# Four residual buffers for the FFN's final sums, and the first unit's sums spread over more places of GpSimd's queue

### What is the reference?

```python
x = x + gate_m * rmsnorm(mix, p["g_post_mix"])
h = rmsnorm(x, p["g_pre_ffn"]) * (1.0 + scale_f) + shift_f
f = jnp.square(jax.nn.relu(h @ p["w_ff1"])) @ p["w_ff2"]   # 2048 -> 8192 -> 2048
x = x + gate_f * rmsnorm(f, p["g_post_ffn"])
```

### Which lines change?

The residual tiles have four buffers. The two new ones lie where `HTU[0]`, the transposed input of unit 0's FFN, was, and are loaded after the last `ff1` of unit 0. SyncE loads tiles 0 to 3 of a unit ahead; then, after the store of tile t is issued (t = 1 to 4), it waits until the store of tile t - 1 has landed and loads tile t + 3. GpSimd's first two sums of unit 0 stand one weight piece earlier, two follow behind the next piece, one behind `ff1(18, 0)`, and the last three behind `ff1(18, 1)`, where three stood behind `ff1(18, 1)` and three behind `ff2(17, 0)` before.

```diff
-    XF = RING2
+    XF = RING2 + [words(A_V + i * 2048, 2048) for i in range(2)]
...
+            if n == 0:
+                for t in range(2):
+                    sty = C("st_y_%d" % t, 16)
+                    e.wait_ge(sty.sem, sty["res", 14 + t])
...
+                p1 = C("ff1_pe")
+                e.wait_ge(p1.sem, p1["last", 15, 1])
+                for t in (2, 3):
+                    load_x1(e, n, t)
+            else:
+                for t in range(4):
+                    sty = C("st_y_%d" % t, 16)
+                    e.wait_ge(sty.sem, sty["fin", 0, 4 + t])
+                    load_x1(e, n, t)
             for t in range(8):
                 if (n, t) == (1, 7):
                     store_last(e)
                 else:
                     store_y(e, n, t)
-                if t + 2 < 8:
-                    sty = C("st_y_%d" % (t % 2), 16)
-                    e.wait_ge(sty.sem, sty["fin", n, t])
-                    load_x1(e, n, t + 2)
+                if 1 <= t < 5:
+                    sty = C("st_y_%d" % (t - 1), 16)
+                    e.wait_ge(sty.sem, sty["fin", n, t - 1])
+                    load_x1(e, n, t + 3)
...
-        behind = {("ff2", 16, 1): (0, 1), ("ff1", 18, 1): (2, 3, 4), ("ff2", 17, 0): (5, 6, 7)}
+        behind = {("ff2", 16, 0): (0, 1), ("ff2", 16, 1): (2, 3), ("ff1", 18, 0): (4,), ("ff1", 18, 1): (5, 6, 7)}
         for p in range(2, len(fsrc)):
             ff_load(e, p)
             for t in behind.get(fsrc[p][0], ()):
                 pool_fin(e, 0, t)
...
     def pool_fin(e, n, t):
-        done, dv, ld = C("ffn_pool"), C("ffn_dve"), C("ld_x_%d" % (t % 2), 16)
+        done, dv, ld = C("ffn_pool"), C("ffn_dve"), C("ld_x_%d" % (t % 4), 16)
         e.wait_ge(ld.sem, ld["fin", n, t])
         e.wait_ge(dv.sem, dv["fin", n, t])
-        done.inc(e.tensor_tensor(out=XF[t % 2][:, :], in0=XF[t % 2][:, :], in1=MO[t], op=ALU.add), ("y", n, t))
+        done.inc(e.tensor_tensor(out=XF[t % 4][:, :], in0=XF[t % 4][:, :], in1=MO[t], op=ALU.add), ("y", n, t))
```

More of the change, by code:

```diff
@@ L1642, in sp_back @@
                 C("ld_gf", 16).inc(e.dma_start(out=GF[:, :], in_=rows_d[1, 1].partition_broadcast(128)), 1)
-            for t in range(8):
-                if t < 2:
-                    sty = C("st_y_%d" % (t % 2), 16)
-                    e.wait_ge(sty.sem, sty["res", 14 + t] if n == 0 else sty["fin", 0, 6 + t])
-                    if n == 0 and t == 0:
+            if n == 0:
+                for t in range(2):
+                    sty = C("st_y_%d" % t, 16)
+                    e.wait_ge(sty.sem, sty["res", 14 + t])
+                    if t == 0:
                         e.wait_ge(ac.sem, ac["xn", 14])
-                    elif n == 0:
+                    else:
                         e.wait_ge(pe_.sem, pe_["tr", 14, 3])
                     load_x1(e, n, t)
-            if n == 0:
                 fa, sr = C("ffn_act"), C("st_rows", 16)
@@ L1662, in sp_back @@
                     store_y(e, n, t)
-                if t + 2 < 8:
-                    sty = C("st_y_%d" % (t % 2), 16)
-                    e.wait_ge(sty.sem, sty["fin", n, t])
-                    load_x1(e, n, t + 2)
-        for k in range(2):
+                if 1 <= t < 5:
+                    sty = C("st_y_%d" % (t - 1), 16)
+                    e.wait_ge(sty.sem, sty["fin", n, t - 1])
+                    load_x1(e, n, t + 3)
+        for k in range(4):
             sty = C("st_y_%d" % k, 16)
@@ L1676, in load_x1 @@
     def load_x1(e, n, t):
-        C("ld_x_%d" % (t % 2), 16).inc(e.dma_start(out=XF[t % 2][:, :], in_=xrows(y_out[n], t)), ("fin", n, t))
+        C("ld_x_%d" % (t % 4), 16).inc(e.dma_start(out=XF[t % 4][:, :], in_=xrows(y_out[n], t)), ("fin", n, t))
     def store_y(e, n, t):
-        po, sty = C("ffn_pool"), C("st_y_%d" % (t % 2), 16)
+        po, sty = C("ffn_pool"), C("st_y_%d" % (t % 4), 16)
         e.wait_ge(po.sem, po["y", n, t])
-        sty.inc(e.dma_start(out=xrows(y_out[n], t), in_=XF[t % 2][:, :]), ("fin", n, t))
+        sty.inc(e.dma_start(out=xrows(y_out[n], t), in_=XF[t % 4][:, :]), ("fin", n, t))
     def store_last(e):
-        po, dv, sty = C("ffn_pool"), C("ffn_dve"), C("st_y_1", 16)
+        po, dv, sty = C("ffn_pool"), C("ffn_dve"), C("st_y_3", 16)
         e.wait_ge(po.sem, po["y", 1, 7])
-        sty.inc(e.dma_start(out=xrows(y_out[1], 7)[:, 0:768], in_=XF[1][:, 0:768]))
+        sty.inc(e.dma_start(out=xrows(y_out[1], 7)[:, 0:768], in_=XF[3][:, 0:768]))
         e.wait_ge(dv.sem, dv["y7"])
-        sty.inc(e.dma_start(out=xrows(y_out[1], 7)[:, 768:2048], in_=XF[1][:, 768:2048]), ("fin", 1, 7))
+        sty.inc(e.dma_start(out=xrows(y_out[1], 7)[:, 768:2048], in_=XF[3][:, 768:2048]), ("fin", 1, 7))
     def pool_back(e):
@@ L1709, in pool_back @@
             pool_fin(e, 1, t)
-        ld, dv, done = C("ld_x_1", 16), C("ffn_dve"), C("ffn_pool")
+        ld, dv, done = C("ld_x_3", 16), C("ffn_dve"), C("ffn_pool")
         e.wait_ge(ld.sem, ld["fin", 1, 7])
         e.wait_ge(dv.sem, dv["fin", 1, 7, 0])
-        done.inc(e.tensor_tensor(out=XF[1][:, 0:768], in0=XF[1][:, 0:768], in1=MO[7][:, 0:768], op=ALU.add), ("y", 1, 7))
+        done.inc(e.tensor_tensor(out=XF[3][:, 0:768], in0=XF[3][:, 0:768], in1=MO[7][:, 0:768], op=ALU.add), ("y", 1, 7))
     def pool_fin(e, n, t):
-        done, dv, ld = C("ffn_pool"), C("ffn_dve"), C("ld_x_%d" % (t % 2), 16)
+        done, dv, ld = C("ffn_pool"), C("ffn_dve"), C("ld_x_%d" % (t % 4), 16)
         e.wait_ge(ld.sem, ld["fin", n, t])
         e.wait_ge(dv.sem, dv["fin", n, t])
-        done.inc(e.tensor_tensor(out=XF[t % 2][:, :], in0=XF[t % 2][:, :], in1=MO[t], op=ALU.add), ("y", n, t))
+        done.inc(e.tensor_tensor(out=XF[t % 4][:, :], in0=XF[t % 4][:, :], in1=MO[t], op=ALU.add), ("y", n, t))
     def pe_back(e):
@@ L2078, in dve_sums @@
             e.wait_ge(done.sem, done.n)
-            ld = C("ld_x_1", 16)
+            ld = C("ld_x_3", 16)
             e.wait_ge(ld.sem, ld["fin", 1, 7])
@@ L2084, in dve_sums @@
             e.wait_ge(done.sem, done.n)
-            done.inc(e.tensor_tensor(out=XF[1][:, 768:2048], in0=XF[1][:, 768:2048], in1=MO[7][:, 768:2048], op=ALU.add), "y7")
+            done.inc(e.tensor_tensor(out=XF[3][:, 768:2048], in0=XF[3][:, 768:2048], in1=MO[7][:, 768:2048], op=ALU.add), "y7")
     def dve_ms(e, G, t):
```

### What did one profiled run look like?

The page is one execution under the profiler, slowest core; times in us unless marked ns, Lnnn a source line. Parts: engine busy times, 40 slices in busy tenths (PEclk is TensorE's granted clock), DMA queues, the critical chain, the costliest instruction groups (busy, mean ns, idle before and its releaser), DMA issues.

```text
span 3082.1 us, 43861 instructions; the slowest of 8 cores (3043.0 to 3082.1 us)
## 1 busy us (share of the span) xinstructions
PE 2692.1 (87%) x14636; PEld 1305.8 (42%) x14892; DVE 1747.8 (57%) x2658; ACT 752.8 (24%) x1384; POOL 544.1 (18%) x465
## 2 busy tenths in 40 slices
PE   1544999888476999999999999999699999999996
PEld 1344544444232444444444444444244444444442
DVE  6745477799767666234545545446334544545447
ACT  1355333333255444311010010003111001010013
POOL 1111022365533222100000000000410000000004
PEclk9986999999788999999999999999799999999998
DMA  9997788777647333555565555444864444444445
GB/s 220 168 265 182 154 170 180 154 164 145 147 108 151 137 123 123 118 88 93 86 105 87 93 86 92 73 83 83 225 131 82 73 78 79 72 83 70 81 69 191
DMA packets 185687, 378.47 MB, mean 123 GB/s; under 512 B 20656, under 2 KB 60400, under 8 KB 173568
## 3 DMA queue, kind: packets, MB, share of 16 engines
q0 software_dynamic: 105200, 207.63, 41.2%
q1 hardware_dynamic: 80272, 168.02, 17.3%
HBM read 508.18 MB, written 75.04 MB: 189 GB/s over the span
## 4 chain that ended last, share of the span: by engine, by line
PE 70%; DMA 11%; DVE 8%; issue 4%; POOL 3%; ACT 3%; SPq 1%; POOLq 1%; DVEq 0%; ACTq 0%
PE PS L1808 28%; PE PS L1833 26%; DMA SB<-w_ada 4%; PE PS L1737 3%; PE PS L1064 3%; DMA rec<-SB 3%; PE PS L1075 2%; PE PS L1083 1%; PE PS L1852 1%; DMA ys<-SB 1%; POOL SB L1702 1%; PE PS L571 1%; DVE SB L1295 1%; POOL SB L1719 1%; DMA SB<-ys 1%
## 5 line engine op out<-in xcount | busy, mean ns | idle before, releaser
L1808 PE MATMUL PS<-SB 128*128 128x512 bf16 x4010 | 883.7, 379 | 5.6 <-ACT SB L1964 1.0
L1833 PE MATMUL PS<-SB 128*128 128x512 bf16 x3763 | 839.0, 382 | 38.8 <-ACT SB L1928 32.8
L2064 DVE TENSOR_TENSOR SB<-PS,SB 128x512 f32<-128x512 f32 x928 | 636.0, 690 | 148.8 <-DVE SB L2064 92.5
L2050 DVE TENSOR_TENSOR SB<-SB 128x512 bf16<-128x512 f32 x256 | 186.9, 731 | 793.1 <-ACT SB L1964 793.1
L1808 PEld LDWEIGHTS PS<-SB 128*128 128x128 bf16 x4096 | 399.7, 98 | 482.5 <-issue 1.5
L1833 PEld LDWEIGHTS PS<-SB 128*128 128x128 bf16 x3840 | 377.2, 98 | 495.7 <-issue 48.3
L1964 ACT ACTIVATE SB<-PS 128x512 f32<-128x512 f32 x256 | 152.5, 597 | 1217.4 <-PE PS L1808 1169.8
L1605 POOL DMA_DIRECT2D SB<-w_ff x128 | 95.0, 742 | 1489.7 <-PE PS L1833 761.9
L1737 PE MATMUL PS<-SB 128*128 128x512 bf16 x1001 | 223.9, 382 | 11.0 <-ACT SB L1509 7.2
L1737 PEld LDWEIGHTS PS<-SB 128*128 128x128 bf16 x1024 | 100.7, 98 | 130.0 <-issue 14.4
L1083 PE MATMUL PS<-SB 128*128 128x512 bf16 x492 | 120.0, 393 | 16.8 <-DVE SB L1319 12.2
(11 more groups left out here) (202 smaller groups left out, 2355.6 us busy)
## 6 DMA issues: line engine op xcount, KB each, us to landing
SB<-w_ff POOLq DMA_DIRECT2D x128, 1024.0 KB, 8.4
SB<-w_ada POOLq DMA_DIRECT2D x80, 512.0 KB, 10.6
SB<-xp SPq DMA_DIRECT2D x16, 1024.0 KB, 6.3
ys<-SB SPq DMA_DIRECT2D x16, 1024.0 KB, 5.7
yp<-SB SPq DMA_DIRECT2D x15, 1024.0 KB, 4.5
SB<-rec SPq DMA_DIRECT2D x32, 386.0 KB, 4.9
rec<-SB SPq DMA_DIRECT2D x16, 516.0 KB, 21.1
SB<-xs SPq DMA_DIRECT2D x8, 1024.0 KB, 44.2
```

The source lines that it names most:

```text
L1808: mm = e.matmul(PS[(G * 8 + i) % 4][:, :], lhsT=wv[:, k, (cc % 2) * 128:(cc % 2 + 1) * 128], rhs=HTU[u][k][:, th * 512:(th + 1) * 512], st ...
L1833: mm = e.matmul(PS[4 + n % 4][:, :], lhsT=AT[G % 2][:, cc, t * 128:(t + 1) * 128], rhs=wv[:, cc, (nb % 2) * 512:(nb % 2 + 1) * 512], start ...
L2050: done.inc(e.tensor_tensor(out=AT[G % 2][:, cc, th * 512:(th + 1) * 512], in0=R, in1=R, op=ALU.mult), ("sq", G, i))
L2064: done.inc(e.tensor_tensor(out=fsl, in0=PS[bank][:, :], in1=fsl, op=ALU.add), ("f", G, n))
```

### How fast was the old version?

| | |
|---|---|
| time, median of 3 runs | 3085.63 us (3075.92 to 3480.2) |
| profiled execution | 3083.66 us, span 3082.1 us on its slowest core (core 2); the other cores 3043.0 to 3080.0 us |
| PE busy | 2692.1 us (87%) |
| DVE busy | 1747.8 us (57%) |
| ACT busy | 752.8 us (24%) |
| POOL busy | 544.1 us (18%) |
| adds of the final sums, L1719 (POOL, 128x2048 f32) | 15, 4595 ns each |
| stores of 1 MB `ys<-SB`, issue to landing | 5.7 us, median |

### What happened to the run time?

Run time went down by 1.3%.

The kernel with the change takes 3042.86 us (median of 4 runs, 3036.63 to 3078.04) against 3083.71 us before, a ratio of 0.9869 with a 95% interval of [0.9833, 0.9906]: 40.9 us less by the medians, 29 to 51 us by the interval. The ratio leaves out executions in which one die ran at a lower granted clock; the medians without them are 3081.79 and 3039.27 us.

What follows compares the result with a forecast made beforehand. TensorE was taken to bound the FFN, except at the change of units and the end. From 3085.6 us, gains of 36 and 8 us gave 3042 us, with a range of 3029 to 3060.

Steps and rivals of the forecast that it cites:

- What bounds the stretch: At the change of units, ff2(16): TensorE waits 32.8 us for ScalarE's copies, these for GpSimd's adds, six adds for residual tiles.
- The clock: In ff2(16): 9 us of the 41.8 us lost are matmuls at half clock (0.59 granted) after the gaps.
- The gain there, 36 us: At the change of units, ff2(16): of 41.8 us lost, 6 us of stall are left and 36 us gained.
- 6 us of stall: In ff2(16) after the change: the stall left over, with TensorE wanting the last tile at about 2200, done near 2202.
- The turns of add and scaling: At the change of units: each tile costs one add, 4.6 us, plus one scaling, an estimated 2.3 us, not overlapping.
- The gain at the end, 8 us: At the kernel's end: 8 us gained from an earlier residual load and VectorE keeping closer to TensorE.
- The wait of 6.9 us: At the kernel's end: the last scaling waits 6.9 us for its residual, whose load now comes long before.
- VectorE's delay: At the kernel's end: VectorE, delayed by late adds, should keep closer to TensorE; counted within the 8 us.
- The sum: Whole kernel: 3085.6 us less 36 us at the change of units and 8 us at the end gives 3042 us.
- The strongest argument against: Around ff2(16): DMA engines, busy at 0.86, set the pace, adds end as late, time stays near 3080 us; no separate chance.
- some us: At the change of units: what loads of tiles 4 to 7 under a DMA share of 0.86 may add.

### Why was the prediction right?

The main cause of the gain of 40.9 us (3083.71 to 3042.86 us) is that the residual tiles' reloads no longer hold up the sums, at the change of units and at the end. Each reload had to wait for the store out of one of only two buffers; with the four buffers alone the kernel took 3047.5 us, a ratio of 0.9885 [0.9847, 0.9923] to the kernel before, and the longest step, `ff2(16)`, fell from 69.5 to 50.1 us. The order of GpSimd's queue took it on to 36.4 us. With earlier places for the sums, the stores leave earlier and so do the reloads behind them: the reload of tile 7 is issued 0.3 us after the step begins instead of 14.7 us, and it takes 16 us to land either way. The order's part is read from this step; the time of the whole kernel, 0.9885 with the buffers alone and 0.9869 [0.9833, 0.9906] with both, is too uncertain to show it.

- *What bounds the stretch.* The prediction read that TensorE waits for ScalarE's copies, these for GpSimd's adds, and six adds 38.3 us for residual tiles. It holds: after the change that wait is 4.4 us, and TensorE's 8.0 instead of 32.8 us.
- *The clock.* It counted 9 us for matmuls at half clock after the gaps. The granted clock over the step rose from 0.71 to 0.91. The loss is not a cost of its own; it shrank with the waits, to about 2.5 us (8.8 us lost in all, 6.2 us of them gaps, medians of eight cores).
- *The gain there, 36 us.* Measured 33.1 us. The term was 3 us too large: 6 us of stall were allowed, and 8.8 us (36.4 - 27.6) were left. The turns of add and scaling were right (predicted 6.9 us a tile, measured 7.1), and so was the stall as a wait: TensorE waited 6.2 us, the same on the four cores where no residual was late. What the allowance left out is the slower matmuls after the gap that remains, 56 in 13.7 us instead of 12.1 on such a core. That the wait itself came out at 6 us is partly luck: by the sum the last add would end 17.8 us into the step (2202 - 2184.2), and the rest was left for late loads. On those four cores it ended 21.2 us into the step, by the turns alone, which began later and took a little longer. The last tile's residual was late too on the other four cores, where the last add began up to 2.1 us later (18.5 instead of 16.4 us into the step).
- *The gain at the end, 8 us.* Measured 11.5 us, all of it due to the buffers (15.2 us with buffers alone, 27.6 us with the order alone, 26.4 us before). The wait of 6.9 us was read rightly. VectorE's delay was under-sized: about 1 us was counted for it, and it was 7.0 us, since each late add stood across the next scaling (4.80 us instead of 2.35) and pushed back the sums out of PSUM. 1.6 us were given back, for the last scaling now meets an add.
- *The sum* was 44 us, and the two stretches give 44.6 us: the two errors cancelled, so the closeness of the total to 3042 us is partly luck. So is part of the rest: the kernel before took 3083.71 us in all its runs and not the 3085.6 us that the sum starts from, and the whole time fell by 40.9 us.
- *The strongest argument against,* that the DMA engines and not the buffers set the pace, fell as the main cause. Over the step the engines moved 227 GB/s at a share of 0.82 before, and move 261 GB/s at a share of 1.03 now, so there was room. With the new order and still two buffers, the transfers could start early and the step took 53.4 us all the same. But it is a real second effect, which the prediction put at "some us". With four buffers in the old order the share was 1.01, a reload took 16.1 us to land instead of 6.2, and the last adds stayed 9.3 to 11.2 us apart. Holding back one weight piece of 1 MB, in a kernel with four buffers and only the first two sums early, took the step from 47.2 to 39.6 us. The Trainium skill, DMA: Bandwidth & Descriptors, section "Issuing engines are not separate DMA queues", says that transfers started by different engines run on the same 16 DMA engines and interleave; the runs agree, for the weight pieces are in GpSimd's queue and the reloads in SyncE's, and the reloads' landing went from 15.7 to 10.5 us (one core) when that piece was moved.
- *What the prediction left unsplit* is how much comes from either half. At the change of units they are worth 19.4 us (buffers alone) and 16.1 us (order alone), and 33.1 us together.

What stays open is what the whole change would gain if the two weight pieces that travel beside its reloads were held back as well. No run does this. On half of the cores no add waits for a residual any more, so little can be left there but the turns of add and scaling.

### What carries over to other kernels?

When a load must follow a store out of the same buffer, the round trip and not the arithmetic is the pace (here 10.7 us a tile with two buffers, adds 2 to 7 from 2181.2 to 2234.7 us, against 7.1 us for the arithmetic): count buffers against the round trip, and look at whoever waits for the consumer, here PSUM banks three engines away. More buffers also put more transfers in flight: here the reload of the last tile took 16 us to land instead of 6, and the gain came from issuing the loads earlier. When such loads are urgent, look at what else the DMA engines carry just then. The weight piece that was held back (7.6 us of the step) was not needed for another 75 us: it was issued at 2190.9 us, and its step began near 2266 us. A load's place in an engine's queue also decides which sums wait behind its wait (29.0 us before the first add of the kernel before). In a sum of terms, count an engine that is made late by a delayed neighbour as well as the wait that the profile names.

### What did the runs show of the hardware?

- An add of GpSimd (128x2048 f32, 4.5 us) and a VectorE instruction whose operands both lie in SBUF hardly run side by side. VectorE's scaling takes 2.35 us alone and 6.3 us when an add runs across it, and the add 4.8 instead of 4.5 us; together that is one tile every 7.1 us, where the two durations alone add up to 6.9. Even a square of 128x512, 0.68 us alone, took 6.59 us across two adds (kernel before, core 2, timeline of DVE; the adds ran from 2158.1 to 2167.1 us):

```profile
2161.03 6.59 DVE L2050 TENSOR_TENSOR SB<-SB 128x512 bf16<-128x512 f32 x1 [1.80 <-ACT SB L1964]
```

- A VectorE sum whose first operand is in PSUM is not held up: in the kernel after, two of them (L2072, at 3017.90 us) took 1.28 us together and a third, at 3019.80 us, 0.69 us, while an add of GpSimd ran from 3018.12 to 3022.65 us; their mean over the kernel is 0.69 us. The Trainium skill, GPSIMD Engine Reference, section "Specifications", names contention between GpSimd and VectorE instructions with two SBUF inputs; these durations agree.
- Earlier adds in the middle of `ff2(15)` cost nothing: that step took 29.8 us both before and after.
